# Prompt attention: the query casts of the next tile in pieces between the steps

### What is the reference?

```python
def swa_attend(q, q_pos, k, v, k_pos, sinks, tab):
    dist = q_pos[:, :, None] - k_pos[:, None, :]
    mask = (dist >= 0) & (dist < WIN_C) & (k_pos[:, None, :] >= 0)
    bias = jnp.transpose(tab[rel_bucket(dist)], (3, 4, 0, 1, 2))
    s = jnp.einsum('bnqgrd,bnkgd->bgrnqk', q, k).astype(jnp.float32) * (HEAD_DIM ** -0.5) + bias
    s = jnp.where(mask, s, -jnp.inf)
    sink = sinks.astype(jnp.float32).reshape(C_KV, C_REP)[:, :, None, None, None]
    m = jnp.maximum(jnp.max(s, axis=-1, keepdims=True), sink)
    e = jnp.exp(s - m)
    p = e / (jnp.sum(e, axis=-1, keepdims=True) + jnp.exp(sink - m))
    return jnp.einsum('bgrnqk,bnkgd->bnqgrd', p.astype(v.dtype), v)
```

### Which lines change?

The number of casts, their place and their waits change; what they compute is the same. In the NSA stage the three casts of a tile stand behind the exponentials of steps 4, 8 and 12. In the SWA stage each cast is halved by heads, and the six pieces stand behind the exponentials of steps 1, 3, 5, 6, 9 and 10. The wait for the low part of the tile before (s_q), whose subtraction reads the odd heads' casts, moves from the first cast to the second; the wait for the scores of two tiles ago (s_sc) stays with the first piece. GpSimd still waits for all pieces of a tile.

```diff
+    parts_q = 2 if swa else 1
+    split_steps = [1, 3, 5, 6, 9, 10] if swa else [4, 8, 12]
...
                 def low_queries(i):
-                    pool.wait_ge(s_qh, 3 * i + 3)
+                    pool.wait_ge(s_qh, 3 * parts_q * (i + 1))
...
-                def split_queries(i):
-                    if i >= 1:
+                def split_queries(i, piece):
+                    x, part = divmod(piece, parts_q)
+                    if piece == 0 and i >= 2:
+                        act.wait_ge(s_sc, (i - 1) * per_tile)
+                    if x and part == 0 and i >= 1:
                         act.wait_ge(s_q, 2 * i)
-                    if i >= 2:
-                        act.wait_ge(s_sc, (i - 1) * per_tile)
-                    (even, even_dst), (odd, odd_dst) = q_tile(i, 0), q_tile(i, 1)
-                    act.copy(even_dst(0), even).then_inc(s_qh, 1)
-                    act.copy(odd_dst(0), odd).then_inc(s_qh, 1)
-                    act.copy(qh[HD:P, :, :], odd).then_inc(s_qh, 1)
-
-                split_queries(0)
+                    src, dst = q_tile(i, int(x > 0))
+                    of = slice(part * feat // parts_q, (part + 1) * feat // parts_q)
+                    out = qh[HD:P, of, :] if x == 2 else dst(0)[:, of, :]
+                    act.copy(out, src[:, of, :]).then_inc(s_qh, 1)
+
+                for piece in range(3 * parts_q):
+                    split_queries(0, piece)
                 act.wait_ge(s_p0, 1)
                 for t in range(n_steps):
-                    if t < n and t % per_tile == 4 and tasks[t][0] + 1 < TT:
-                        split_queries(tasks[t][0] + 1)
                     copy_groups(act, 0, t)
...
                             act.activation(esink[:, unit % 2, :], sin[:, unit % 2, :], ACT.Exp).then_inc(s_esink, 1)
+                        if t % per_tile in split_steps and tasks[t][0] + 1 < TT:
+                            split_queries(tasks[t][0] + 1, split_steps.index(t % per_tile))
```

### Where does the old version spend its time?

One profiled execution on the slowest core, in us unless ns is written; L12 is line 12 of the kernel. 1 busy time (PEld: TensorE's weight loads), 2 busy tenths in 40 slices (PEclk: granted clock), 3 DMA queues, 4 the chain that ended last, 5 costly groups with the idle time before them and its releaser, 6 DMA issues. The chain is left out here.

```text
span 3239.7 us, 51196 instructions
## 1 busy us (share of the span) xinstructions
PE 2961.1 (91%) x19708; PEld 2840.1 (88%) x19708; DVE 1437.7 (44%) x3278; ACT 942.7 (29%) x1663; POOL 730.2 (23%) x518
## 2 busy tenths in 40 slices
PE   7988997659999799999999999958789999999998
PEld 6988886359997599999999999847789999999998
DVE  4517772446776434432432443156633441441441
ACT  4214444235553232111211122146532210110211
POOL 1124551012111132222222223112122222222221
PEclk9998998757999799999999999969889999999999
DMA  6224551032002511111111111010021111111112
GB/s 176 76 85 128 154 149 56 1 92 86 1 2 80 210 41 39 52 46 46 45 47 45 52 40 52 21 41 1 14 56 39 46 52 46 39 49 49 45 45 74
DMA packets 270119, 195.94 MB, mean 60 GB/s; under 512 B 56389, under 2 KB 260287, under 8 KB 263408
## 3 DMA queue, kind: packets, MB, share of 16 engines
q1 hardware_dynamic: 262859, 143.19, 15.5%
q0 software_dynamic: 6912, 50.33, 4.4%
q10 hardware_dynamic: 184, 0.20, 0.0%
HBM read 176.64 MB, written 24.42 MB: 62 GB/s over the span
## 5 line engine op out<-in xcount | busy, mean ns | idle before, releaser
L578 PE MATMUL ps<-xf_hi,w_hi 128*128 128x344 f32 x2352 | 756.5, 322 | 9.9 <-POOL w_lo L569 9.9
L580 PE MATMUL ps<-xf_hi,w_lo 128*128 128x344 f32 x2352 | 752.9, 320 | 0.0
L579 PE MATMUL ps<-xf_lo,w_hi 128*128 128x344 f32 x2352 | 752.2, 320 | 0.0
L569 POOL TENSOR_TENSOR w_lo<-w_raw,w_hi 128x1024 fp32r<-128x1024 f32 (+1 forms) x162 | 384.8, 2375 | 1476.1 <-ACT w_hi L565 1476.1
L578 PEld LDWEIGHTS ps<-xf_hi,w_hi 128*128 128x128 f32 x2352 | 443.4, 189 | 11.3 <-issue 11.2
L579 PEld LDWEIGHTS ps<-xf_lo,w_hi 128*128 128x128 f32 x2352 | 443.3, 188 | 0.7 <-issue 0.7
L580 PEld LDWEIGHTS ps<-xf_hi,w_lo 128*128 128x128 f32 x2352 | 443.3, 188 | 0.0
L578 PE MATMUL ps<-hid_hi,w_hi 128*128 128x344 f32 x1056 | 339.4, 321 | 0.0
L580 PE MATMUL ps<-hid_hi,w_lo 128*128 128x344 f32 x1056 | 337.6, 320 | 0.0
L579 PE MATMUL ps<-hid_lo,w_hi 128*128 128x344 f32 x1056 | 336.9, 319 | 0.0
L565 ACT CAST w_hi<-w_raw 128x1024 fp32r<-128x1024 f32 (+1 forms) x162 | 165.6, 1022 | 386.5 <-PE ps L580 384.0
(11 more groups left out here) (554 smaller groups left out, 5375.4 us busy)
## 6 DMA issues: line engine op xcount, KB each, us to landing
w_raw<-in_ffn_w_up_dram SPq DMA_DIRECT2D x44, 512.0 KB, 3.8
w_raw<-in_ffn_w_gate_dram SPq DMA_DIRECT2D x44, 512.0 KB
w_raw<-in_ffn_w_down_dram SPq DMA_DIRECT2D x32, 448.0 KB, 3.5
w_raw<-in_ffn_w_down_dram SPq DMA_DIRECT2D x16, 512.0 KB, 3.7
w_raw<-in_a_w_in_dram SPq DMA_DIRECT2D x14, 512.0 KB, 4.0
w_raw<-in_c_w_in_dram SPq DMA_DIRECT2D x10, 512.0 KB, 4.0
residual<-hT SPq DMA_DIRECT2D x1, 4128.0 KB
hT<-residual SPq DMA_DIRECT2D x1, 4128.0 KB, 17.3
```

Of the source, the lines that this page charges most:

```text
L569: pool.tensor_tensor(self.parts.lo[:, slot, 0:kt, :], self.raw[:, slot, 0:kt, :], self.parts.hi[:, slot, 0:kt, :].bitcast(F32), ALU.subtra ...
L578: pe.matmul(psum, w_hi, x_hi, start=(a == 0), stop=False)
L579: pe.matmul(psum, w_hi, x_lo, start=False, stop=False)
L580: ins = pe.matmul(psum, w_lo, x_hi, start=False, stop=(a == kt - 1))
```

### What were the times without the change?

| | us |
|---|---|
| median of 3 runs | 3235.95 (3233.51 to 3251.05) |
| span of the profiled execution | 3239.7 |
| TensorE busy in it | 2961.1 (91%) |
| ScalarE busy | 942.7 (29%) |
| VectorE busy | 1437.7 (44%) |
| GpSimd busy | 730.2 (23%) |
| NSA attention over the prompt begins, in the span | about 705 |
| SWA attention over the prompt, in the span | about 2149 to 2322 |

### Faster or slower?

New time over old: 0.9949, so faster.

The median went from 3243.02 us (3233.51 to 3251.14, 10 runs) to 3227.68 us (3219.02 to 3232.82, 10 runs). The ratio is 0.9949 with a 95% interval of 0.9937 to 0.9960, so about 0.5% less: 16.5 us by the ratio, 15.3 us by the medians. The profiled execution has a span of 3217.2 us beside 3239.7 us; it was the fastest of the ten, so this pair differs by more than the medians do.

A forecast was written before the change was run, and what follows sets the result against it. The scores-minimum-exponential loop, no engine being full, was taken to bound the sliding-window stage. Saving 1.3 us in each of seven tiles, 9 us, plus 1 us in the first attention stage gave 3226 us, range 3212 to 3238.

The forecast's parts named there:

- loop of scores, minimum and exponential: Sliding-window stage: no engine is full; scores, running minimum, exponential and back to scores set the pace, 4.30 us per four steps.
- The stall of the run: Sliding-window stage: ending TensorE's 2.36 us wait behind three casts, with the transposes waiting behind it, saves 2.4 to 3 us a tile.
- The prediction's tile without a stall: Sliding-window stage: four steps take 4.30 us between two sink exponentials, so sixteen steps take 17.2 us.
- excess of 4.1 us: Sliding-window stage: a query tile lasts 21.3 us, 4.1 us more than sixteen steps at 17.2 us.
- The pieces: Six 616 ns casts on ScalarE, with about 0.4 us free a step, each show 0.2 us: 1.2 us a tile.
- 20.4 us at best: Sliding-window tile after the change: 21.3 + 1.2 + 0.9 - 3 us.
- GpSimd's late start: GpSimd subtracts only after step 10's piece: 0.6 + 4.7 us against 4.5 us until the next tile's scores; gives back 0.9 us.
- The clock: Sliding-window stage: spread gaps should keep the clock up, so 1.3 us a tile is taken instead of 0.3 to 0.9.
- The first attention stage: NSA stage: TensorE waited for exponentials only 3.6 us altogether, so a gain of 1 us is taken.
- The strongest way to the other side: Sliding-window stage: all six pieces cost 0.62 us, GpSimd's wait grows to 2 us; tile 24.0 us, kernel 3255 us.

### Why the time fell by 0.5%, and which steps of the prediction failed

**The cause.** The time fell because the query casts no longer stall the sliding-window stage in one run. A query tile without casts lasts 18.21 us. With the three casts of 1.04 us in a run, 3.12 us of ScalarE, it lasted 21.32 us at full clock, 3.11 us more. With the same casts as six pieces of 0.62 us, spread over the steps, it lasts 19.17 us. Seven tiles carry casts, and 7 x 2.15 = 15.0 us, an estimate from these tiles, is most of the 16.5 us that the kernel lost (0.9949 of before, 0.9937 to 0.9960). With the pieces in this stage alone the kernel took 0.9954 of before. With the casts left in one run, moved behind the exponential, it took 1.0000. With the casts whole but spread, one each behind steps 1, 5 and 9, it took 0.9984: 19.92 us for a tile at full clock, with the sink add held for 1.89 us, and 21.16 to 22.34 us for three of five tiles, in which the clock dropped. So the spreading ends the stall, but the gain needed the halves too; whether by their size or by where GpSimd's start then falls was not separated. That the loop of scores, minimum and exponential sets the pace there is the prediction's reading; no run tested it.

**The forecast.** It said 3226 us from 3235.95, about 10 us less, with faster by over 0.5% at 0.2 and within 0.5% at 0.74. The measured 0.51% is on that bound. The direction was right; the gain was put too small, for the reasons below. That the new median, 3227.68 us, lies so near to 3226 is in part luck: the kernel before, 3235.95 us in its first three runs, had a median of 3243.02 us in ten.

**The stall of the run.** It was put at 2.4 to 3 us a tile, from a TensorE wait of 2.36 us. That was about right: the tile was 3.11 us longer than one without casts. Part of this may be GpSimd's, as in that tile it held up the sink exponential by 0.75 us; the run moved behind the exponential, in tiles without such a hold-up, cost 2.36 us. The prediction's tile without a stall, 16 steps at four in 4.30 us, was too short: it left out the transposes of the output, with which four steps take 5.31 us. Its excess of 4.1 us should have been 3.1; the sum did not use it.

**The pieces (the step that failed).** Each piece was said to show 0.2 us, because ScalarE had about 0.4 us free in a step, and six of them 1.2 us a tile. Measured: nothing over a tile. This term is the difference between the 20.4 us at best of the forecast and the 19.17 us measured. With GpSimd's subtraction cut short and all six pieces in place, tiles lasted 18.20 us, as without casts. Two units grew by about 0.25 us each and the next one fell from 4.30 to 3.78 us: the delay was taken back a few steps later. So the free time of one step was not the limit here; the slack over several steps was. Even a whole cast of 1.04 us left the length of its unit at 5.31 us when it stood alone behind step 5. The 3.12 us of the run did not fit.

**GpSimd's late start.** The forecast added 0.9 us a tile, because the scores of the next tile would wait for GpSimd. The size was right, 0.96 us, the path only in part. That wait is there, 1.28 us, but with the last pieces two steps earlier it was gone and the tiles lasted 19.25 us. What remained there was the sink add of VectorE, which adds two SBUF operands and is held while GpSimd subtracts: 1.15 us in place of 0.16 after the change, 0.83 us with the earlier pieces. This is no new cost: in the full-clock tile before the change it took 1.19 us. ScalarE's sink exponential waits for this addition, and VectorE's next copy stands behind it. With GpSimd's operations cut from 2.36 to 0.45 us both hold-ups and the whole 0.96 us were gone. How much each of the two would cost alone was not separated; the earlier pieces show that the one at the sink add, with pieces set closer together, costs as much as both.

**The clock.** The forecast said that with the gaps spread out the clock would stay up, and went from 0.3 to 0.9 us a tile to 1.3 for it, so 0.4 to 1.0 us, without a row for the price. This came true: in five tiles before, the granted clock dropped to the lower level (1.2 GHz) in four, and two lasted 21.89 us and one 22.55 us in place of 21.32; after, it was 1.00 in each. That is another 0.57 + 1.23 + 0.57 = 2.4 us in that trace, about 0.5 us a tile.

**The first attention stage.** It was said to give 1 us. With the casts spread in that stage alone the kernel took 1.0000 of before (0.9988 to 1.0012), so no gain shows, though 1 us would be lost in that interval. In the one pair of profiles this stage was 9.5 us shorter after the change, which looks like a gain. It goes with the clock, which rose to 2.4 GHz at about 770 us before and about 745 us after, by the table in stretches of 20 us. With the old run of casts in that stage it also rose early in another trace, and the stage took 301.4 us beside 300.1 us. So this moment differs from execution to execution with the same form of the casts; why was not tested.

**The strongest way to the other side** had all pieces at full cost and a wait of 2 us for GpSimd, 24.0 us a tile. The wait came, at 1.28 us, but the cost of the pieces was none.

### What carries over to other kernels?

Work of an engine that is not full is worth spreading in pieces that the pipeline's slack over several steps can take back; what counted here was whether the delay was recovered over a tile, not whether a piece fitted into one idle gap. Price such a change by the length of a period with the work and without it, which here the last tile showed for nothing. Then follow what the moved work triggers on the other engines: here all that the pieces still cost came from the GpSimd operations that start behind the last one.

### What did the runs show of the hardware?

An addition of VectorE with two SBUF operands of 128x4 takes 0.16 us, and while GpSimd subtracts SBUF tensors it ends only with GpSimd's instruction. After the change it began at 2270.85 us and took 1.15 us, to 2272.00; GpSimd's subtraction ended at 2269.63 + 2.35 = 2271.98. With whole casts spread it took 1.89 us, to 2214.82 us, and GpSimd ended at 2214.80. In the full-clock tile before the change it took 1.19 us, to 2196.25 us, and GpSimd ended at 2196.23. The addition of the sums, with one operand in PSUM, is not held. In the kernel with the earlier pieces it ran inside GpSimd's second subtraction (2277.24 to 2279.60 us):

```profile
2277.44 0.14 DVE L1552 TENSOR_TENSOR sums<-ps,esink 128x4 f32<-128x4 f32 x1
```

The Trainium skill, page "SBUF — State Buffer", section "SBUF: two separate sides", says that VectorE and GpSimd share a port pair as an exclusive lock, and that a VectorE operation "with two SBUF inputs" takes part in it only against a GpSimd operation that reads SBUF; the one that comes second waits for the whole of the other. The traces agree: 1.19, 1.15, 0.83 and 1.89 us in place of 0.16.

TensorE's granted clock drops and returns inside the sliding-window stage. Before the change, with a wait of TensorE of 2.36 us in each tile, it fell to 1.2 GHz for a while in four of five tiles; after it, with a wait of 1.28 us, in none. With whole casts spread, a wait of 1.21 us was followed by a stretch at 1.2 GHz, where the first scores matmul took 0.56 us in place of 0.36, and three of five tiles had such a stretch; in another tile of that run a wait of 1.21 us was followed by none. With the run of casts behind the exponential three tiles stayed at full clock with waits of 2.16 and 2.17 us. So the length of the wait alone does not tell whether the clock falls, and what else does stays open.
